# Feed-forward blocks with weights on the left: three products of 256 columns in place of one of 512 and one of 256

## The diff under test

The narrow blocks issue three matmuls of 256 columns for each weight tile, all into columns 0 to 255 of the bank (`pe_narrow` in place of `pe_turned`; the projections of the gated linear attention keep `pe_turned`). The copy of the upper half and the addition go. In f3 and f4 ScalarE applies Silu straight from the bank and VectorE multiplies the up result from the bank. In f1 and f2 ScalarE copies the row scales once to `HB[:, 0, 0:256]`, and VectorE scales each half as it reads it from the bank.

```diff
+        def pe_narrow(e, name):
+            b, at, end, width, kts = blocks[name]
+            for j in range(at, end):
+                _, n, _, k0 = chunks[j]
+                for s in range(2):
+                    yield s, j - at
+                    o = ps[:, bank_of(name, s), 0:256]
+                    if k0 == 0 and ev_count[name, s] > 1:
+                        e.wait_ge(S(f"ev{bank_of(name, s)}"), ev_count[name, s] - 1)
+                    for c in range(n):
+                        kt, w = k0 + c, slice(c * width + s * P, c * width + s * P + P)
+                        if s == 0 and c == 0:
+                            e.wait_ge(S("wh"), j + 1)
+                        e.matmul(o, wh_of(j)[:, w], XTH[:, kt, :], start=kt == 0, stop=False)
+                        e.matmul(o, wh_of(j)[:, w], XTL[:, kt, :], start=False, stop=False)
+                        if s == 0 and c == 0:
+                            e.wait_ge(S("wl"), j + 1)
+                        ins = e.matmul(o, wl_of(j)[:, w], XTH[:, kt, :], start=False, stop=kt == kts - 1)
...
@@ pe_ffn
             for c0, n in NARROW:
                 for part in "gu":
-                    for now in pe_turned(e, f"{f}{part}{c0}"):
+                    for now in pe_narrow(e, f"{f}{part}{c0}"):
...
@@ ScalarE, ffn, narrow, gate block
-                            if t is not None:
-                                copy_part(f"{f}g{c0}", t, SG[:, i % 2, 256 * t:256 * t + 256])
+                            if t is not None and f not in SCALED_FFNS:
...
+                                e.wait_ge(*product(f"{f}g{c0}", t))
+                                e.activation(SG[:, i % 2, 256 * t:256 * t + 256], ps[:, bank_of(f"{f}g{c0}", t), 0:256],
+                                             ACT.Silu).then_inc(ev(f"{f}g{c0}", t)[0], 1)
...
+                                    if f in SCALED_FFNS:
+                                        e.wait_ge(*filled(("rsb", f)))
+                                        e.activation(HB[:, 0, 0:256], ps[:, aux_bank(("rsb", f)), 0:256],
+                                                     ACT.Copy).then_inc(emptied(("rsb", f))[0], 1)
...
@@ ScalarE, ffn, narrow, up block
-                            if t is not None:
-                                if t == 0 and i >= 2:
-                                    e.wait_ge(S("hl"), len(NARROW) * FFNS.index(f) + i - 1)
-                                copy_part(f"{f}u{c0}", t, HB[:, 2 + i % 2, 256 * t:256 * t + 256])
...
@@ VectorE, ffn, narrow, gate block
-                                both_parts(f"{f}g{c0}", t, 4 * k + t + 1, SG[:, i % 2, half[t]])
-                                if t == 1 and f in SCALED_FFNS:
...
-                                    v = SG[:, i % 2, :].rearrange("p (a n) -> p a n", a=2)
-                                    e.tensor_tensor(v, v, roots(f), ALU.mult).then_inc(S("scaled"), 1)
+                                if f in SCALED_FFNS:
+                                    o = product_of(f"{f}g{c0}", t)
...
+                                    e.tensor_tensor(SG[:, i % 2, half[t]], o, HB[:, 0, 0:256], ALU.mult).then_inc(
+                                        ev(f"{f}g{c0}", t)[0], 1)
...
@@ VectorE, ffn, narrow, up block
-                            both_parts(f"{f}u{c0}", t, 4 * k + t + 3, HB[:, 2 + i % 2, half[t]])
+                            o = product_of(f"{f}u{c0}", t)
+                            if f in SCALED_FFNS:
+                                e.scalar_tensor_tensor(HB[:, 2 + i % 2, half[t]], o, 0.5, HB[:, 0, 0:256], ALU.mult,
+                                                       ALU.mult).then_inc(ev(f"{f}u{c0}", t)[0], 1)
+                            else:
+                                e.wait_ge(*ev(f"{f}g{c0}", t))
+                                e.tensor_tensor(HB[:, 2 + i % 2, half[t]], o, SG[:, i % 2, half[t]],
+                                                ALU.mult).then_inc(ev(f"{f}u{c0}", t)[0], 1)
...
```

More of the change, by code:

```diff
@@ L674, in pe_seven @@
                 ins.then_inc(S("used"), 1)
+        def pe_narrow(e, name):
[16 more added lines that the diff above has]
+                        ins = e.matmul(o, wl_of(j)[:, w], XTH[:, kt, :], start=False, stop=kt == kts - 1)
+                    if s == 1:
+                        ins.then_inc(S("used"), 1)
+                    elif j == end - 1:
+                        ins.then_inc(S("mm0"), 1)
+                yield None
         def pe_turned(e, name):
@@ L1229, in narrow @@
                         for t in block(f"{f}g{c0}"):
-                            if t == 0 and i - 2 in SEVEN[f]:
-                                e.wait_ge(S("sl"), PAIRS * FFNS.index(f) + SEVEN[f].index(i - 2) + 1)
-                            if t is not None:
-                                copy_part(f"{f}g{c0}", t, SG[:, i % 2, 256 * t:256 * t + 256])
+                            if t is not None and f not in SCALED_FFNS:
+                                if t == 0 and i - 2 in SEVEN[f]:
+                                    e.wait_ge(S("sl"), PAIRS * FFNS.index(f) + SEVEN[f].index(i - 2) + 1)
+                                e.wait_ge(*product(f"{f}g{c0}", t))
+                                e.activation(SG[:, i % 2, 256 * t:256 * t + 256], ps[:, bank_of(f"{f}g{c0}", t), 0:256],
+                                             ACT.Silu).then_inc(ev(f"{f}g{c0}", t)[0], 1)
                             if t is None and steps == 0:
@@ L1245, in narrow @@
                         for t in block(f"{f}u{c0}"):
-                            if t is not None:
-                                if t == 0 and i >= 2:
-                                    e.wait_ge(S("hl"), len(NARROW) * FFNS.index(f) + i - 1)
-                                copy_part(f"{f}u{c0}", t, HB[:, 2 + i % 2, 256 * t:256 * t + 256])
-                            if t is None and steps == 0:
-                                if f in SCALED_FFNS:
-                                    e.wait_ge(S("scaled"), len(NARROW) * FFNS.index(f) + i + 1)
+                            if t is None and steps == 0 and f in SCALED_FFNS:
                                 for r in range(2):
@@ L1258, in narrow @@
                                 advance(side)
-                def copy_part(name, t, dst):
-                    e.wait_ge(*product(name, t))
-                    e.activation(dst, ps[:, bank_of(name, t), 256:512], ACT.Copy).then_inc(S("part"), 1)
                 def high_h(i):
-                    e.wait_ge(S("hsum"), len(NARROW) * FFNS.index(f) + i + 1)
+                    if f in SCALED_FFNS:
+                        e.wait_ge(S("hsum"), len(NARROW) * FFNS.index(f) + i + 1)
+                    else:
+                        for r in range(2):
+                            e.wait_ge(*ev(f"{f}u{NARROW[i][0]}", r))
                     e.activation(HH[:, 4 + 2 * i:6 + 2 * i, :].rearrange("p a n -> p (a n)"), HB[:, 2 + i % 2, :],
@@ L1887, in low_h @@
                         low(key, HL[:, 0:4, rows(t)], aux4(key), HH[:, 0:4, rows(t)])
-                def both_parts(name, t, copied, dst):
-                    e.wait_ge(S("part"), copied)
-                    e.tensor_tensor(dst, ps[:, bank_of(name, t), 0:256], dst, ALU.add).then_inc(ev(name, t)[0], 1)
                 def low_narrow(i):
@@ L1940, in low_sums @@
                         S("sl"), 1)
-                def roots(f):
-                    return ps[:, aux_bank(("rsb", f)), 0:256].unsqueeze(1).broadcast_to([P, 2, 256])
                 def narrow():
@@ L1951, in narrow @@
                             if t is not None:
-                                both_parts(f"{f}g{c0}", t, 4 * k + t + 1, SG[:, i % 2, half[t]])
-                                if t == 1 and f in SCALED_FFNS:
[L1954 to L1957, removed]
-                                    v = SG[:, i % 2, :].rearrange("p (a n) -> p a n", a=2)
-                                    e.tensor_tensor(v, v, roots(f), ALU.mult).then_inc(S("scaled"), 1)
+                                if f in SCALED_FFNS:
+                                    o = product_of(f"{f}g{c0}", t)
+                                    if i == 0 and t == 0:
+                                        e.wait_ge(*emptied(("rsb", f)))
+                                    e.tensor_tensor(SG[:, i % 2, half[t]], o, HB[:, 0, 0:256], ALU.mult).then_inc(
+                                        ev(f"{f}g{c0}", t)[0], 1)
                             elif steps == 0:
@@ L1975, in narrow @@
                             if t == 1:
-                                for r in range(2):
-                                    e.wait_ge(*ev(f"{f}u{c0}", r))
                                 if f in SCALED_FFNS:
[L1979 to L1990, removed]
+                                    for r in range(2):
+                                        e.wait_ge(*ev(f"{f}u{c0}", r))
+                                    e.wait_ge(S("silu"), len(NARROW) * FFNS.index(f) + i + 1)
@@ L1991, in narrow @@
```

(6 more changed lines are left out.)

## The computation

```python
def swiglu(x, w_gate, w_up, w_down):          # f1, f2; x comes from rmsnorm
    return (jax.nn.silu(x @ w_gate) * (x @ w_up)) @ w_down      # 1024 -> 2816 -> 1024

def swiglu_ffn(x, w_gu, w_down):              # f3, f4
    gate, up = jnp.split(x @ w_gu, 2, axis=-1)
    return (jax.nn.silu(gate) * up) @ w_down
```

## Where the time went without the edit

| | before |
|---|---|
| time, median of 3 | 1215.94 us |
| the profiled execution: span | 1213.3 us |
| TensorE matmul busy | 1201.9 us (99%), 6097 |
| TensorE weight load busy | 1009.4 us (83%) |
| VectorE busy | 944.2 us (78%) |
| ScalarE busy | 678.2 us (56%) |
| granted TensorE clock, mean | 0.999 |

### Its profile

One profiled execution on the slowest core, in us unless ns is written; L12 is line 12 of the kernel. 1 busy time (PEld: TensorE's weight loads), 2 busy tenths in 40 slices (PEclk: granted clock), 3 DMA queues, 4 the chain that ended last, 5 costly groups with the idle time before them and its releaser, 6 DMA issues.

```text
span 1213.3 us, 16284 instructions
## 1 busy us (share of the span) xinstructions
PE 1201.9 (99%) x6097; PEld 1009.4 (83%) x6097; DVE 944.2 (78%) x1404; ACT 678.2 (56%) x973; POOL 42.4 (3%) x85
## 2 busy tenths in 40 slices
PE   9999999999999999999999999999999999999997
PEld 7888888888778888888888888888887888888886
DVE  5999997756676666888987677786998777687797
ACT  7466655446666455665646554565554554566561
POOL 2000002100000000000000001000000000000000
PEclk9999999999999999999999999999999999999999
DMA  8676566755545556666557656566566544766652
GB/s 280 191 206 191 172 211 203 246 175 148 151 144 174 178 186 201 181 193 190 186 182 181 200 185 224 167 193 202 171 211 214 168 139 139 233 185 192 189 187 74
DMA packets 150654, 225.83 MB, mean 186 GB/s; under 512 B 8152, under 2 KB 85984, under 8 KB 150576
## 3 DMA queue, kind: packets, MB, share of 16 engines
q1 hardware_dynamic: 148048, 216.10, 56.7%
q0 software_dynamic: 2512, 8.69, 2.6%
q10 hardware_dynamic: 16, 0.00, 0.0%
HBM read 223.72 MB, written 1.05 MB: 185 GB/s over the span
## 4 chain that ended last, share of the span: by engine, by line
PE 90%; DVE 5%; issue 0%; ACT 0%; DVEq 0%
PE ps L691 21%; PE ps L603 15%; PE ps L618 15%; PE ps L610 15%; PE ps L695 11%; PE ps L528 2%; PE ps L673 2%; PE ps L668 2%; PE ps L671 2%; DVE wl L1767 2%; PE ps L858 1%; PE ps L871 1%; DVE X L2027 0%; PE ps L1074 0%; PE ps L841 0%
## 5 line engine op out<-in xcount | busy, mean ns | idle before, releaser
L1767 DVE TENSOR_TENSOR wl<-raw,wh 128x1024 fp32r<-128x1024 f32 (+1 forms) x405 | 477.0, 1197 | 81.1 <-ACT wh L1145 79.2
L1145 ACT ACTIVATE wh<-raw 128x1024 fp32r<-128x1024 f32 (+1 forms) x405 | 408.3, 1032 | 57.8 <-PE ps L618 17.3
L691 PE MATMUL ps<-XT,wh 128*128 128x512 f32 x1216 | 424.4, 395 | 0.1
L695 PE MATMUL ps<-XT,wl 128*128 128x256 f32 x1216 | 338.7, 279 | 0.0
L691 PEld LDWEIGHTS ps<-XT,wh 128*128 128x128 f32 x1216 | 228.0, 187 | 53.3 <-DVE SGf L1892 0.4
L695 PEld LDWEIGHTS ps<-XT,wl 128*128 128x128 f32 x1216 | 229.0, 188 | 0.2
L603 PE MATMUL ps<-wh,XT 128*128 128x512 f32 x510 | 203.2, 398 | 0.0
L610 PE MATMUL ps<-wl,XT 128*128 128x512 f32 x510 | 199.3, 391 | 0.3 <-DVE wl L2606 0.2
L618 PE MATMUL ps<-wh,XT 128*128 128x512 f32 x510 | 158.0, 391 | 0.0
L603 PEld LDWEIGHTS ps<-wh,XT 128*128 128x128 f32 x510 | 95.8, 188 | 20.8 <-issue 0.5
L610 PEld LDWEIGHTS ps<-wl,XT 128*128 128x128 f32 x510 | 95.9, 188 | 20.5 <-DVE wl L2606 1.6
(11 more groups left out here) (339 smaller groups left out, 1415.0 us busy)
## 6 DMA issues: line engine op xcount, KB each, us to landing
raw<-in_ffn_w_gu_dram SPq DMA_DIRECT2D x88, 512.0 KB, 4.2
raw<-in_w_in_dram SPq DMA_DIRECT2D x56, 512.0 KB, 4.2
raw<-in_ff_w_up_dram SPq DMA_DIRECT2D x44, 512.0 KB, 4.6
raw<-in_ff_w_down_dram SPq DMA_DIRECT2D x44, 512.0 KB, 3.8
raw<-in_ffn_w_down_dram SPq DMA_DIRECT2D x44, 512.0 KB, 4.1
raw<-in_ff_w_gate_dram SPq DMA_DIRECT2D x40, 512.0 KB, 4.1
raw<-in_gla_w_in_dram SPq DMA_DIRECT2D x24, 512.0 KB, 4.5
raw<-in_moba_w_in_dram SPq DMA_DIRECT2D x24, 512.0 KB, 4.7
```

What stands on the lines that cost most here:

```text
L691: e.matmul(o, wh_of(j)[:, w], XT[:, kt, :, :].rearrange("p a n -> p (a n)"), start=kt == 0, stop=False)
L695: ins = e.matmul(o[:, 0:256], wl_of(j)[:, w], XTH[:, kt, :], start=False, stop=kt == kts - 1)
L1145: e.activation(wh_of(j)[:, 0:m], source(j), ACT.Copy).then_inc(S("wh"), 1)
L1767: e.tensor_tensor(wl_of(j)[:, 0:m], source(j), wh_of(j)[:, 0:m].bitcast(F32), ALU.subtract).then_inc(S("wl"), 1)
```

## Measured

New time over old: 1.0114, so slower.

| | before | after |
|---|---|---|
| time, median | 1215.84 us | 1229.29 us (1229.06 to 1229.55) |
| ratio | | 1.0114, interval 1.0102 to 1.0126 |
| the profiled execution: span | 1213.3 us | 1227.4 us |
| TensorE matmul busy | 1201.9 us, 6097 | 1215.8 us, 7249 |
| weight load busy | 83% | 87% |

The account below looks back on a forecast made before the run. TensorE was taken to bound the kernel. From 1215.84 us, 1,152 shorter tiles were to save 2.3 to 3.8 us and the readout 0.3 us; the forecast was 1213.2 us, between 1210.5 and 1219.

Parts of the forecast that it names:

- That TensorE bounds the kernel here: Narrow blocks: TensorE, busy 1201.9 us or 99% of the span, sets the time and has no idle time there.
- what the other engines gain hardly shortens it: Narrow blocks: ScalarE's lost copies, about 54 us, and VectorE's lost adds and scalings lie off the path.
- The sum: Narrow blocks: 1,152 pairs become triples, each 0.002 to 0.003 us shorter, given as 2.3 to 3.8 us less.
- the 0.3 us for the readout: Narrow blocks: banks come free sooner and weights may be split sooner, which TensorE does not need; given 0.3 us.
- The old pair: Narrow blocks before: matmuls of 512 and 256 columns for one weight tile, taken to repeat every 0.3533 us.
- The triple: Narrow blocks after: three matmuls of 256 columns for one weight tile, expected at 0.350 to 0.3513 us.
- The strongest way to the other side: Narrow blocks: full weight loads pace matmuls at 0.120 to 0.128 us, kernel 1224 to 1251 us; slower by over 0.2%: 0.25.

## Review

### Why the kernel became slower, and why the prediction was wrong

**The main cause.** In the narrow blocks, where the weights are the stationary operand, the change streams the same columns in more matmuls, and every further matmul with its weight load cost about 13 ns of TensorE, which is the engine that sets the time and is never idle in these blocks. The pace, from the start of one weight tile to the start of the next, went from 0.347 us (512 and 256 columns) to 0.360 us (three times 256) in three of the four feed-forwards, and from mostly 0.354 to 0.360 us in the first; over 1,152 tiles the profiles show 13.6 us, and the time rose by 13.45 us. With the 512-column matmul divided in the old kernel and nothing else changed, in seven tiles of eight, the time rose by 11.6 us. With the old pair of matmuls and the new readout it was 1213.6 us, 15.7 us under the changed kernel. Dividing 894 other 512-column matmuls, in products with the operands the other way round, cost 16.5 us, some of it as a slower pace of their undivided neighbours. So it is the number of matmuls, not the narrow blocks, the readout or the columns that they accumulate into.

**That TensorE bounds the kernel here, and that what the other engines gain hardly shortens it: right, with the gain put too low.** The copies and additions went (VectorE 944 to 894 us busy, ScalarE 678 to 631 us) and bought little. The prediction gave the new readout 0.3 us; alone it brought 1.6 us (ratio 0.9988, interval 0.9979 to 0.9997), no more than the spread of the kernel before, whose 25 executions beside it took 1213.84 to 1215.97 us. In the profiles that is one event: in the kernel before, a weight load in the first feed-forward waited 0.41 us for a bank to be read out, and the blocks behind it ran at 0.354 us a tile instead of 0.347 until they ended. The row, from the timeline of weight loads of the kernel before:

```profile
65.88 0.19 PEld L691 LDWEIGHTS ps<-XT,wh 128*128 128x128 f32 x1 [0.41 <-DVE SGf L1892]
```

With the new readout that wait is absent and so is the slow pace. With the wide products divided and the old readout, a wait of 0.32 us in the first feed-forward was again followed by the slow pace; but the third and fourth ran at it throughout, and there no load waited. So the slow pace does not need the wait; whether the wait can bring it on was not tested.

**The sum, 1,152 times 0.002 to 0.003 us less: wrong, and this is the step that failed.** (Its 3.8 us belong to 0.0033 us. With the 0.3 us for the readout it leads to between 1211.8 and 1213.3 us; the forecast of 1213.2 us stands at the cautious end.) Both of its terms were off, and both towards a gain. The old pair was put at 0.3533 us, read in one stretch (the attention projections), and taken for all narrow blocks; three of four feed-forwards run at 0.347. The triple was put at 0.350 to 0.351, from a projection whose weights are 16 columns wide and from four matmuls in a row with full weights; a long row with full weights runs at 0.360. The difference of 2 to 3 ns less became 13 ns more. The evidence against it stood in the same trace: the wide products start 0.2275 us apart for 512 columns, 213 ns at 2.4 GHz, so a matmul costs some 14 ns besides its columns, and one more for each tile could be expected to cost about as much.

The Trainium skill, TensorE: Matmul & The Clock Gate, section on the back-to-back issue gap, gives the gap of a matmul taken by itself, without the load that comes with each in a real stream, as columns divided by 2.4 and 2.5 ns more; that rule gives an estimate of 109 ns for 256 columns. In this stream of loads and matmuls it is 120 ns, and 227 ns for 512 where the rule gives 216; the measurement decides.

**The strongest way to the other side: its pace came true, its mechanism only in part.** It said that full weight loads could pace a long row at 0.120 to 0.128 us a matmul, 1224 us at the lower end. The pace was 0.120 us. The total came out 5 us higher because the old pair, from which it counted, was taken 6 ns too slow in three of the four feed-forwards. Loads do not quite set that pace: a load laid bare took about 0.113 us (a pair of 512 and 128 columns ran at 0.340 us a tile, of which the long matmul by its usual spacing is 0.227), less than 0.120. But they are close behind it. Cutting one of three matmuls from 256 to 128 columns saved 11 ns of its 53, as then the loads set the pace (0.116 us each); halving the width of two loads of three saved 8 to 11 ns a tile with all columns kept. The same page of the Trainium skill, section LDWEIGHTS, gives a load its weight columns divided by 1.2, an estimate of 107 ns for 128; the trace's 113 ns is near that, while the duration that the profile prints, 187 to 192 ns, is neither.

**What stays open.** Of what the 13 ns consist was not settled. Part depends on the load's width; a rest stays with loads of 64 columns. Every matmul added in these runs brought a load with it, so what a matmul without one would cost is not shown. Nor is it known what selects between the two paces, 0.347 and 0.354 us, for identical instructions.

### What to carry to other kernels

Where TensorE is never idle, count matmuls as well as columns: here each cost its columns at 2.4 a nanosecond and about 13 ns more (up to 17 ns where a 512-column one was divided among others), so halves that can stream together should, even if their sum then costs two other engines 50 us each that they have to spare. With a weight load of 128 columns for each matmul, going under 256 streaming columns saves little (11 ns of the 53 expected for 128 columns less), as a load needs 0.113 to 0.116 us and starts only with the matmul ahead of it. Before you price a change by a pace, measure that pace in every stage that it touches, over many instructions of the same shape with the same weights: a difference of 2% in it was larger than the effect that was forecast.

### What the runs showed of the hardware that was not expected

- Identical instruction streams have two paces. The pair of 512 and 256 columns takes 0.347 us or 0.354 us a tile, at the same granted clock, and keeps one for tens of microseconds up to a whole feed-forward of 100; with the wide products divided, the untouched narrow blocks of two feed-forwards changed from the fast to the slow one (100.4 to 102.3 us each), without a wait of a weight load. The triple with full weights showed only 0.360.
- A short matmul makes its successor longer: with 128 columns ahead of 512 the short one was followed after 0.06 us, and the successor of the long one started 0.28 us behind it instead of 0.23.
- The share of time with a weight load under way reads 100% in the narrow blocks afterwards, with loads of 192 ns that start every 120 ns; it says that loads overlap, not that they set the pace.
